# Sums of squares from token-major copies, three slots of split weights and an eighth ring buffer in an encoder layer

## The diff under test

The sums of squares no longer pass through TensorE. Copies with a token in each partition (`memtok`, new in HBM, and an early read of `xtok`), 2 x 128 tokens by 2,048 each, 2.10 MB for `mem` and 2.10 MB for `x`, are loaded into `squares` and a place that other data takes later, and ScalarE squares each in place with `accum_out`, at units 9, 11, 20 and 21 of its program. One small TensorE product moves 64 of the sums to the upper partitions. Three slots of split weights instead of four; eight ring buffers from the start instead of seven, and nine late ones instead of ten (17 in all, as before); eight warm-up products instead of four.

```diff
-RAW_SLOTS = 7
-UNIT_SLOTS = 4
-WARM_UP = 4
...
-LATE_SLOTS = (35, 42, 44, 48, 49, 50, 51, 52, 53, 58)
...
+RAW_SLOTS = 8
+UNIT_SLOTS = 3
+WARM_UP = 8
...
+LATE_SLOTS = (35, 42, 44, 48, 49, 50, 51, 52, 58)
...
+        tok_place = na_place[:]
...
+        tok = (squares[:], following(tok_place, "tok_1", [P, D]))
...
@@ -320,7 +323,7 @@
                         sp.wait_ge(lo_ready, splits_before(u) + 1) if u in SPLIT else sp.wait_ge(unit_done, u + 1)
                 elif n in LATE_SLOTS:
 
-                    sp.wait_ge(*((g_scored, 2), (keyT, 2), (a_pv, 2), *[(unit_done, SPLIT[-1] + 1)] * 6, (px, 8)
+                    sp.wait_ge(*((g_scored, 2), (keyT, 2), (a_pv, 2), *[(unit_done, SPLIT[-1] + 1)] * (UNIT_SLOTS + 2), (px, 8)
                                  )[LATE_SLOTS.index(n)])
                 sp.dma_start(raw[slot[n]], wstream[n].rearrange("p (k c) -> p k c", c=CH)).then_inc(raw_landed[slot[n]], 16)
...
+            for t in range(NT):
+                sp.dma_start(tok[t], memtok[t]).then_inc(m_tok[t], 16)
 
             for n in range(RAW_SLOTS, TILES):
                 if n < RAW_SLOTS + 4:
 
                     i = n - RAW_SLOTS
                     sp.wait_ge(mT_lo, 2 * i + 2)
-                    sp.wait_ge(m_gram, i + 1)
                     sp.dma_start(stage[:, 1024 * i:1024 * (i + 1)], xT[i]).then_inc(xT_landed[i], 16)
                 load(n)
-                if n == 14:
+                if n == RAW_SLOTS + 4:
+                    for t in range(NT):
+                        sp.wait_ge(m_summed, t + 1)
+                        sp.dma_start(tok[t], xtok[t]).then_inc(x_tok_early[t], 16)
+                if n == 18:
+                    sp.wait_ge(x_summed, 1)
                     sp.dma_start(wg2, wg2s.rearrange("p (d c) -> p d c", d=2)).then_inc(wg2_landed, 16)
...
-            pool.wait_ge(m_ssq_ready, 1)
+            pool.wait_ge(m_summed, 2)
...
             pool.wait_ge(x_ssq_ready, 1)
+            pool.wait_ge(x_summed, 2)
             inv_rms(ssq_x, rstd_x, D, rstd_x_ready)
...
                     split(u)
+                if u in (9, 11, 20, 21):
+
+                    n, t = (0, (u - 9) // 2) if u < 20 else (1, u - 20)
+                    act.wait_ge((m_tok, x_tok_early)[n][t], 16)
+                    act.activation(tok[t], tok[t], ACT.Square, accum_out=(ssq_m, ssq_x)[n][:, t:t + 1]
+                                   ).then_inc((m_summed, x_summed)[n], 1)
...
-                if u == 11:
-                    dve.wait_ge(m_gram, 4)
-                    dve.wait_ge(const_landed, 16)
-                    gram_diagonal(4, ssq_m).then_inc(m_ssq_ready, 1)
...
                 if u == 22:
-                    dve.wait_ge(x_gram, 4)
-                    link(dve.tensor_tensor(diag_own, ps[TQ:P, 6, T:T + TQ], fold[TQ:P], ALU.mult))
-                    dve.tensor_reduce(ssq_x[TQ:P, NT:NT + 1], diag_own, AX, ALU.add)
-                    link(gram_diagonal(6, ssq_x))
+                    dve.wait_ge(x_ssq_moved, 1)
+                    dve.tensor_copy(ssq_x[TQ:P, NT:NT + 1], ps[TQ:P, 6, 0:1])
                     dve.tensor_copy(ssq_x[0:TQ, NT:NT + 1], ssq_x[0:TQ, 0:1]).then_inc(x_ssq_ready, 1)
...
-            def gram(k, bank):
-
-                for t in range(NT):
-                    tok = stage_T[:, k, t * P:(t + 1) * P]
-                    mm = pe.matmul(ps[:, bank + t, 0:P], tok, tok, start=k == 0, stop=k == KT - 1, skip_group_check=True)
-                return mm
...
             pe.wait_ge(zeroed, 1)
             for _ in range(WARM_UP):
                 pe.matmul(ps[:, 7, :], k_e[:, 0, 0, 0:P], k_e[:, 0].rearrange("p d t -> p (d t)"), start=True, stop=True)
...
             for u in range(U_END):
                 s = splits_before(u) % UNIT_SLOTS
-                if u < 8:
-                    if u < 2:
-                        pe.wait_ge(*((memT_first, 16), (memT_landed[0], 16))[u])
-                    elif u % 2 == 0:
-                        pe.wait_ge(memT_landed[u // 2], 16)
-                    for k in (2 * u, 2 * u + 1):
-                        mm = gram(k, 4)
-                    if u % 2:
-                        mm.then_inc(m_gram, 1)
-                if u in (13, 15, 17, 19):
-                    i = (u - 13) // 2
-                    pe.wait_ge(xT_landed[i], 16)
-                    for k in range(4 * i, 4 * i + 4):
-                        gram(k, 6)
-                        own_tok = stage_T[:, k, 0:TQ]
-                        mm = pe.matmul(ps[TQ:P, 6, T:T + TQ], own_tok, own_tok, start=False, stop=k == KT - 1,
-                                       skip_group_check=True)
-                    mm.then_inc(x_gram, 1)
...
                 if u in SPLIT:
                     pe.wait_ge(lo_ready, splits_before(u) + 1)
...
                 if u == 19:
-                    pe.wait_ge(m_ssq_ready, 1)
                     pe.wait_ge(k_scaled, 1)
                     key_T(4).then_inc(keyT, 1)
+                if u == 21:
+
+                    pe.wait_ge(x_summed, 1)
+                    pe.wait_ge(const_landed, 16)
+                    pe.matmul(ps[TQ:P, 6, 0:1], fold2[0:TQ, TQ:P], ssq_x[0:TQ, 0:1], start=True, stop=True
+                              ).then_inc(x_ssq_moved, 1)
                 if u == 24:
                     pe.wait_ge(gate_lo, 1)
                     pe.wait_ge(x_ssq_ready, 1)
```

More of the change, by code:

```diff
@@ L135, with build_layer @@
 Y_AT = [(12, 1, 85), (0, 5, 98), (4, 5, 106), (8, 6, 111)]
-def build_layer(nc, wstream, xT, memT, xtok, vec, consts, maskb, gate_w, wg2s, bias_in, out):
+def build_layer(nc, wstream, xT, memT, memtok, xtok, vec, consts, maskb, gate_w, wg2s, bias_in, out):
     with ExitStack() as ctx:
@@ L216, in build_layer @@
         bias = sb("bias", [P, 4, T])[:]
-        diag = squares[:, 0:NT * P].rearrange("p (t c) -> p t c", t=NT)
-        diag_own = squares[TQ:P, NT * P:NT * P + TQ]
         gla_place = next_place()
@@ L264, in build_layer @@
         zeroed = sem("zeroed")
-        m_gram, m_ssq_ready, rstd_m_ready = sem("m_gram"), sem("m_ssq_ready"), sem("rstd_m_ready")
-        x_gram, x_ssq_ready, rstd_x_ready = sem("x_gram"), sem("x_ssq_ready"), sem("rstd_x_ready")
+        m_tok = [sem(f"m_tok{t}") for t in range(NT)]
+        x_tok_early = [sem(f"x_tok_early{t}") for t in range(NT)]
+        m_summed, rstd_m_ready = sem("m_summed"), sem("rstd_m_ready")
+        x_summed, x_ssq_moved, x_ssq_ready, rstd_x_ready = (sem(n) for n in
+                                                            "x_summed x_ssq_moved x_ssq_ready rstd_x_ready".split())
         mT_hi, mT_lo, xT_hi, xT_lo = sem("mT_hi"), sem("mT_lo"), sem("xT_hi"), sem("xT_lo")
@@ L533, in _ @@
                         act.wait_ge(xT_lo, 8)
-                        act.wait_ge(x_gram, 4)
                     for d, b in enumerate((V_BGF, V_BGB)):
@@ L656, in stationary_lo @@
                                                 ALU.subtract)
-            def gram_diagonal(bank, ssq):
-                link(dve.tensor_tensor(diag, ps[:, bank:bank + NT, 0:P], ident.unsqueeze(1).to_broadcast([P, NT, P]), ALU.mult))
-                return dve.tensor_reduce(ssq[:, 0:NT], diag, AX, ALU.add)
             def times_up(f):
@@ L1212 @@
     wg2s = wg2s.reshape(4 * RANK, 2 * CH)
-    memT = by_columns(mem)
+    memT, memtok = by_columns(mem), np.ascontiguousarray(mem.reshape(NT, P, D))
     key = np.arange(T)
@@ L1225 @@
         in_maps.append({
-            "wstream": wstream, "xT": by_columns(xr), "memT": memT, "xtok": np.ascontiguousarray(xr.reshape(NT, P, D)),
+            "wstream": wstream, "xT": by_columns(xr), "memT": memT, "memtok": memtok, "xtok": np.ascontiguousarray(xr.reshape(NT, P, D)),
             "vec": vec, "consts": consts, "maskb": maskb, "gate_w": gate_w,
```

## The program it belongs to

```python
def rms_norm(x, g):
    return x * lax.rsqrt(jnp.mean(x * x, axis=-1, keepdims=True) + RMS_EPS) * g

proj = rms_norm(x, attn_norm) @ w_in        # gated linear attention, neighbourhood and memory groups
kv = rms_norm(mem, mem_norm) @ mem_wkv      # keys and values of the cross-attention
x = x + concat(y_gla, y_na, y_mem) @ w_out
gate, up = split(rms_norm(x, ffn_norm) @ ffn_w13)
x = x + (silu(gate) * up) @ ffn_w2
```

## The kernel as it stood

| what | value |
|---|---|
| median of three runs | 615.74 us (614.41 to 616.57) |
| the profiled execution: its own time, its span on the page | 618.57 us, 616.1 us |
| TensorE matmul busy | 518.5 us, 84% of the span |
| ScalarE busy, VectorE busy | 124.7 us, 113.5 us |
| moved by DMA | 190.87 MB, mean 310 GB/s |
| share of the chain that ended last: DMA, TensorE | 50%, 49% |

### One profiled run, no edit

The page is one execution under the profiler, slowest core; times in us unless marked ns, Lnnn a source line. Parts: engine busy times, 40 slices in busy tenths (PEclk is TensorE's granted clock), DMA queues, the critical chain, the costliest instruction groups (busy, mean ns, idle before and its releaser), DMA issues.

```text
span 616.1 us, 6114 instructions; the slowest of 8 cores (612.8 to 616.6 us)
## 1 busy us (share of the span) xinstructions
PE 518.5 (84%) x2504; PEld 256.9 (42%) x2504; DVE 113.5 (18%) x187; ACT 124.7 (20%) x211; POOL 39.4 (6%) x43
## 2 busy tenths in 40 slices
PE   5999999999999999999987677667766766666676
PEld 3888867575765666434332222222222222212222
DVE  3737432176352102102000000000000000000002
ACT  4636421384232333102100000000000000000010
POOL 1001211031141010100000000000000000000000
PEclk9999999999999999999989999999899999999998
DMA  7999827779999999999999999999999999999995
GB/s 206 316 335 332 238 79 227 274 253 292 327 328 270 332 340 341 340 339 312 344 344 339 341 335 339 329 331 340 342 333 340 324 334 340 340 338 344 334 327 172
DMA packets 27755, 190.87 MB, mean 310 GB/s; under 512 B 3216, under 2 KB 3344, under 8 KB 5328
## 3 DMA queue, kind: packets, MB, share of 16 engines
q1 hardware_dynamic: 27728, 190.48, 93.6%
HBM read 190.21 MB, written 0.26 MB: 309 GB/s over the span
## 4 chain that ended last, share of the span: by engine, by line
DMA 50%; PE 49%; DVE 0%; SPq 0%; ACT 0%; issue 0%
DMA raw<-wstream 23%; PE ps L855 19%; PE ps L862 14%; DMA w_late<-wstream 11%; DMA memory<-wstream 10%; DMA A_late<-wstream 5%; PE ps L894 3%; PE ps L942 3%; PE ps L1083 2%; PE ps L869 2%; PE ps L875 1%; PE ps L1015 1%; PE ps L918 1%; PE ps L993 1%; PE ps L1030 1%; PE ps L1051 1%
## 5 line engine op out<-in xcount | busy, mean ns | idle before, releaser
L862 PE MATMUL ps<-raw,x1T_s 128*64 128x512 f32 x296 | 74.2, 619 | 26.9 <-DMA raw<-wstream 26.7
L855 PE MATMUL ps<-w_hi,A_hi 128*128 128x512 f32 x160 | 65.7, 411 | 3.8 <-DVE w_lo L651 3.8
L855 PE MATMUL ps<-w_lo,A_hi 128*128 128x512 f32 x160 | 63.2, 395 | 0.0
L855 PE MATMUL ps<-w_hi,A_lo 128*128 128x512 f32 x160 | 63.1, 394 | 0.0
L664 DVE TENSOR_TENSOR hT_s<-ps,silu_g 128x256 f32<-128x256 f32 x11 | 4.7, 425 | 309.3 <-PE ps L869 309.3
L862 PE MATMUL ps<-w_late,x1T_s 128*64 128x512 f32 x192 | 46.8, 612 | 16.6 <-DMA w_late<-wstream 16.6
L651 DVE TENSOR_TENSOR w_lo<-raw,w_hi 128x1024 fp32r<-128x1024 f32 x38 | 49.7, 1319 | 41.8 <-ACT w_hi L447 41.7
L862 PEld LDWEIGHTS ps<-raw,x1T_s 128*64 128x64 f32 x296 | 18.0, 138 | 74.4 <-DMA raw<-wstream 53.8
L447 ACT ACTIVATE w_hi<-raw 128x1024 fp32r<-128x1024 f32 x38 | 39.6, 1057 | 29.3 <-PE ps L855 17.2
L862 PE MATMUL ps<-raw,own_x 128*64 128x512 f32 x160 | 39.5, 605 | 0.0
L855 PEld LDWEIGHTS ps<-w_hi,A_hi 128*128 128x128 f32 x160 | 30.5, 190 | 17.3 <-issue 5.9
(11 more groups left out here) (176 smaller groups left out, 503.0 us busy)
## 6 DMA issues: line engine op xcount, KB each, us to landing
raw<-wstream SPq DMA_DIRECT2D x93, 1024.0 KB, 24.0
w_late<-wstream SPq DMA_DIRECT2D x32, 1024.0 KB, 33.2
A_late<-wstream SPq DMA_DIRECT2D x16, 1024.0 KB, 33.7
k_e<-wstream SPq DMA_DIRECT2D x9, 1024.0 KB, 33.6
keys_gla<-wstream SPq DMA_DIRECT2D x8, 1024.0 KB, 33.5
memory<-wstream SPq DMA_DIRECT2D x8, 1024.0 KB, 33.7
stage<-wstream SPq DMA_DIRECT2D x7, 1024.0 KB, 32.9
stage<-xT SPq DMA_DIRECT2D x4, 512.0 KB, 18.4
```

What stands on the lines that cost most here:

```text
L855: mm = pe.matmul(ps[:, BANK[c] + t, :], tokens(2 * q + k, part, t), w[:, s, k, :], start=q == 0 and k == 0 and n == 0, stop=q == 7 and k = ...
L862: mm = pe.matmul(ps[k * TQ:(k + 1) * TQ, bank, :], stationary(k), raw[slot[u // 2]][:, 2 * (u % 2) + k, :], start=first, stop=last)
```

## Forecast, written ahead of the run

TensorE bounds up to about 200 us, then the DMA stream. TensorE saves about 21 us, about 8 handed back; queue idle 27.6 us less 12.6 for copies and 5 kept gives a 10 us gain: 606 us, between 600 and 612.5.

## Measured

New time over old: 0.9887, so faster.

The changed kernel takes 608.25 us (median of four runs, 607.28 to 609.73) against 615.18 us for the kernel before beside it (614.41 to 616.57): ratio 0.9887, 95% interval 0.9856 to 0.9918, so 6.9 us faster, or 1.1%. The profiled execution took 607.28 us, with spans of 600.8 to 605.1 us on its cores.

What follows compares the result with a forecast made beforehand.

Steps and rivals of the forecast that it cites:

- The products cost TensorE 19.8 us, and the end is set there: Projections: sum-of-squares products removed from TensorE, 6.2 us for memory, 13.6 for x; counts only as far as the queue follows.
- The longer warm-up saves 1.8 us: Start of the kernel: more warm-up products fill the pause before the first unit, saving TensorE 1.8 us.
- The copies hand back about 8 us of TensorE's lead: Projections: ScalarE's in-order squares hold up splits until the x and memory copies land, returning about 8 us of TensorE's gain.
- Four squares cost ScalarE little by themselves: ScalarE's program: four squares are added work; the prediction lists them without giving a time of their own.
- The copies fill the queue's idle time, at most 15 us come off, and 5 us stay idle: DMA queue, 60 to 200 us: 27.6 us idle, copies take 12.6, at best 15 come off, 5 kept as idle.
- The eighth buffer shortens the idle time: DMA queue, 110 to 200 us: an eighth ring buffer shortens the remaining idle time; no separate size given.
- The way to the other side: ScalarE's waits starve TensorE as long as products took, queue idle stays, copies' bytes add: about 622 us; slower, chance 0.08.

## Looking back

### Why the prediction was right

The main cause of the measured gain: TensorE, which sets the pace of the projections and through the ring that of the weight stream, was relieved of 19.9 us of products, and ScalarE's in-order waits for the token-major copies handed back 16 of the 22 us that this and an earlier first unit made. In the traces TensorE came to the same late projection product at 195.56 us instead of 201.50, 5.9 us earlier; the median time fell by 6.9 us (608.25 against 615.18 us). That the sums of squares are the cause is shown by a run that changed them alone, with ring, slots and warm-up as before: the median core of the dies at full clock took 601.5 us against 609.0. A gain of 10 us, 606 us within 600 to 612.5, had been forecast.

- *The products cost TensorE 19.8 us, and the end is set there.* Right. They took 19.9 us in the trace. Leaving out 15 of their 16 blocks, with no copies, made the median core of the dies at full clock 17.2 us faster (ratio of the times 0.9701, 0.9622 to 0.9780) and brought that late product forward to 180.76 us, 17.7 us ahead of a run on the same chip that kept the products and changed the ring alone.
- *The longer warm-up saves 1.8 us.* About right for the core that was read: the first unit ends at 14.52 us instead of 16.60, 2.1 us, of which 0.55 us is an earlier start (11.44 against 11.99 us) and the rest the shorter unit. It is not the same on every core: with four warm-up products 12 of 32 cores, in the traces of four kernels, had a granted clock under 1.00 in the first 15 us; with eight, none of 32. And most of the gain does not need it: the 601.5 against 609.0 us were measured with four.
- *The copies hand back about 8 us of TensorE's lead.* This is the term that was mis-sized: 16 us. The pauses were right in kind and in place: ScalarE reaches the square of the first memory copy 10.16 us before it lands, and the splits behind it in program order wait with it; later the copies of x do the same. TensorE's pauses alone are 7.64 + 3.63 = 11.3 us. What was left out of the sum is the clock behind them. After each pause the granted clock is 0.50 (47.2 to 51.4 us, 79.8 to 85.4 us), that is 1.2 GHz, and the products start 0.43 us apart; then it is 1.00, that is 2.4 GHz, and they start 0.23 us apart: ten products that are 0.2 us late each make 2.0 us after the first pause, and two units that take 8.41 us instead of 5.66 make 2.75 us after the second. 11.3 + 4.8 = 16.1 us, and 19.9 + 2.1 - 16.1 = 5.9 us is what the late product shows. The Trainium skill, "TensorE: Matmul & The Clock Gate", section "Architectural detail: the array is 16× 32×32, not 1× 128×128", states that ScalarE takes its queue strictly in order; the trace agrees, with two splits that start at 44.79 us, behind a square that waited for its data until 42.88 us.
- *Four squares cost ScalarE little by themselves.* Right: 1.9 us each. The Trainium skill, "ScalarE: Activation LUTs", section "What ACT_TABLE_LOAD costs", gives 186 ns and 0.833 ns a column for an instruction with immediate scale and bias, an estimate of 1,892 ns for 2,048 columns; the trace has 1,895 to 1,912. It is the waiting for their data that costs.
- *The copies fill the queue's idle time, at most 15 us come off, and 5 us stay idle.* This sum gave the forecast's 10 us. Right as a ledger, but the 5 us came from no row, and more stayed: idle time fell from 27.6 us in 60 to 200 us to 6.7, with 2.6 behind it, 9.3 us together, and 27.6 - 12.6 - 9.3 = 5.7 us. That is close to the 5.9 us by which the late product came earlier. The bytes were hardly a second price: with the same bytes, the squares moved later in ScalarE's program and the copies of `mem` two tiles earlier in the queue, TensorE waited 1.1 us instead of 6.1, and the kernel took 608.26 us where the changed kernel, beside it on a chip of lower clock, took 612.06. In four kernels on one chip, with and without the copies, the core ended 407.1 to 410.4 us behind that late product. (The kernel before ended 415.1 us behind it in its profiled execution; why stays open.) The queue idled because TensorE held the buffers; the bytes went where it had idled. That they cost nothing at all was not isolated.
- *The eighth buffer shortens the idle time.* Not seen in the time: ring and slots alone gave a ratio of 0.9979 (0.9945 to 1.0013), which leaves room for up to 3 us.
- *The way to the other side*, ScalarE starving TensorE for as long as the products took, came three quarters true (16 of 22 us); its other two parts, that the queue's idle time stays and the extra bytes add to the time, did not. That 608.25 us still lies within the range owes something to its width: with 16 us in place of 8, the forecast's sum for TensorE comes to 21 - 16 = 5 us.

### What to carry to other kernels

When a sum moves from a busy engine to an idle one that works in order, price not the instruction (1.9 us here) but the wait for its data: everything behind it in that program waits with it, and if TensorE runs dry, the slower clock behind the pause comes on top (4.8 us on 11.3). Put such a step as late as its reader allows, or its load earlier in the queue; doing both, with the same bytes, took 3.8 us more off (608.26 against 612.06 us). Where one engine paces a ring, look for one product late in its program and compare when it starts in every trace: here, in seven of eight traces, the end of the core came 406.5 to 410.4 us behind it. The eighth, of the kernel before, showed 415.1 us, so look at more than one execution.

### What the runs showed of the hardware

The same change was worth 1.1% (0.9856 to 0.9918) in the runs of the result and 2.1% (0.9763 to 0.9816) in later ones, on a chip whose cores were all granted a mean clock of 0.93 to 0.96 instead of 0.97 to 1.00. The lower clock is taken in the projections, where TensorE is the limit (the changed kernel's clock from 15 to 60 us there was 0.83, its queue's share in 110 to 200 us 0.85). A likely reading, not shown, is that TensorE work taken away weighs more there, and that the copies, which land by the queue's pace, are waited for less: 6.1 us instead of 11.3. These are the readings of two sets of runs, and the share of each was not separated.
